# Weights and rows loaded during the delta rule, query squares and key scaling on other engines, router scores from raw rows

## What was changed

The turned rows and the first 512 columns of the z weights are loaded during the delta rule, into space that it has done with (`small`, `v_channels`). The latents are turned by TensorE between the z and query products instead of all at once; the query weights come in column groups of 384. ScalarE squares and sums the queries as it empties them, in place of VectorE; VectorE scales the keys of three groups of heads in place of GpSimd, and GpSimd the fourth during the heads. The router's scores are computed from raw x: gain is multiplied into the router's weights, the shift's share is a product of its own, and the rows' inverse roots multiply the scores in `experts`. The choice matrix is made for one pair of experts at a time, the counts are summed in 4 products instead of 20 narrower or repeated ones (10 products of 16 columns before, two records each), several tiles of `experts` have one copy instead of two, there are 4 late rooms (LATE_ROOMS = 4) instead of 1, and the transposes that bring the weighted choice round stand behind gate and up.

```diff
+    def add_apart(self, nk, nn):
+
+        i = len(self.plan)
+        self.plan.append((nk, nn, []))
+        self.slot.append(self.slot[-1])
+        self.before.append(None)
+        self.rank.append(i)
+        self.goal.append(0)
+        self.apart[i] = self.kit.counter("weights_landed_apart", 32)
+        return i
...
-    m["in_z"] = Matrix(stream, w, columns(OFF_Z, OFF_SMALL), KD)
-    m["uq"] = Matrix(stream, a["w_uq_2"][0], columns(0, HEADS * QK), 3)
+    m["in_z"] = Matrix(stream, w, columns(OFF_Z + 512, OFF_SMALL), KD, apart=[(OFF_Z, 512)])
+    m["uq"] = Matrix(stream, a["w_uq_2"][0], columns(0, HEADS * QK, 2 * QK), 3)
...
+        z_weights = [channels[:, t * D:(t + 2) * D].rearrange("p (k n) -> p k n", n=512) for t in (0, TA - 2)]
+        hT_x = small[:, :, :].rearrange("p t n -> p (t n)")[:, 0:KD * SEQ].rearrange("p (k n) -> p k n", k=KD)
+        rows_landed = kit.counter("rows_landed_early", 16)
...
+        def load_rows(sp):
+            hT, h_park, landed = rows_early
+            sp.wait_ge(given.sem, given(4))
+            sp.dma_start(hT, h_park).then_inc(landed.sem, 16)
+
+        def load_weights(sp, part):
+            dst, src, tiles = weights_early[part]
+            last_use = max(b for b in range(N) if batches[b][1] in tiles)
+            for c in chains:
+                sp.wait_ge(c.rest_ready.sem, c.rest_ready(outers(last_use) + 1))
+            sp.dma_start(dst, src).then_inc(weights_landed.sem, 16)
...
+                if b == 2:
+                    load_rows(sp)
+                if b == N - 2:
+                    load_weights(sp, 0)
+                if b == N - 1:
+                    load_weights(sp, 1)
...
-            def turn_tile(t):
-                pe.wait_ge(scaled.sem, scaled(t + 1))
-                if t == 0:
+            def turn_part(j):
+                h, t = j // TX, j % TX
+                flow.wait_taken(pe, last + j + 1)
+                if j < 2:
                     wait_kept(pe, JOBS - 1)
                 else:
-                    for side in range(2):
-                        pe.wait_ge(kept[side].sem, kept[side]((KD, JOBS - KD)[side] + t))
-                for h in range(2):
-                    for q in range(4):
-                        ins = nc.tensor.transpose(kit.ps[:, 6 + h, q * P:(q + 1) * P], normed[:, t, (4 * h + q) * P:(4 * h + q + 1) * P], kit.ident)
-                    ins.then_inc(turned.sem, 1)
-
-            def score(t):
-                for side in range(2):
-                    pe.wait_ge(kept[side].sem, kept[side]((KD, JOBS - KD)[side] + t + 1))
-                for k in range(KD):
-                    ins = nc.tensor.matmul(kit.ps[:, 4, t * E:(t + 1) * E], hT[:, k, t * P:(t + 1) * P], router[:, k, :], start=(k == 0), stop=(k == KD - 1))
+                    pe.wait_ge(kept[1 - j % 2].sem, kept[1 - j % 2]((JOBS - KD, KD)[j % 2] + j // 2))
+                for q in range(4):
+                    at = (4 * h + q) // 2 * 2 * P + q % 2
+                    ins = nc.tensor.transpose(kit.ps[:, 6 + j % 2, q * P:(q + 1) * P], x[:, t, at:at + 2 * P - q % 2:2], kit.ident)
+                ins.then_inc(turned.sem, 1)
+
+            def score(t, h):
+                j = h * TX + t
+                pe.wait_ge(kept[1 - j % 2].sem, kept[1 - j % 2]((JOBS - KD, KD)[j % 2] + j // 2 + 1))
+                for k in range(4 * h, 4 * h + 4):
+                    ins = nc.tensor.matmul(kit.ps[:, 4 + t % 2, t // 2 * E:t // 2 * E + E], hT[:, k, t * P:(t + 1) * P], router[:, k, :], start=(k == 0), stop=(k == KD - 1))
                 return ins
+
+            def score_shift():
+                pe.wait_ge(router_ready.sem, router_ready(1))
+                nc.tensor.matmul(kit.ps[:, 5, 2 * E:3 * E], kit.part("ones"), shift_sums[:, :], start=True, stop=True)
...
-            behind[last + TX + 1] = lambda: turn_tile(0)
-            behind[last + TX + 2] = lambda: (turn_tile(1), flow.wait_taken(pe, last + TX), pe.wait_ge(loaded.sem, loaded(32)), score(0))
-            behind[last + TX + 3] = lambda: (turn_tile(2), score(1))
+            behind[last + TX] = lambda: (turn_part(0), turn_part(1))
+            behind[last + TX + 1] = lambda: (turn_part(2), turn_part(3), turn_part(4))
+            behind[last + TX + 2] = lambda: (turn_part(5), score_shift(), score(0, 0), score(0, 1), score(1, 0))
+            behind[last + TX + 3] = lambda: (turn_part(6), score(1, 1), score(2, 0))
...
-            turn_tile(TX - 1)
-            score(TX - 2)
-            score(TX - 1).then_inc(scored.sem, 1)
+            score(3, 0)
+            turn_part(7)
+            score(2, 1)
+            score(3, 1).then_inc(scored.sem, 1)
...
+            step(dve, nc.vector.tensor_tensor(shifted_router[:, :, :], router[:, :, :], shift2.unsqueeze(2).broadcast_to([P, KD, E]), ALU.mult))
+            nc.vector.tensor_reduce(shift_sums[:, :], shifted_router[:, :, :].rearrange("p k e -> p e k"), AX_X, ALU.add)
+            step(dve, nc.vector.tensor_tensor(router[:, :, :], router[:, :, :], g2[:, :].unsqueeze(2).broadcast_to([P, KD, E]), ALU.mult))
+            dve.sem_inc(router_ready.sem, 1)
...
-                return [(P, nn, lambda w, j, k, t=t: (cqT[:, k, t * P:(t + 1) * P], w[:, j, :]), put_act(q[:, t, n0:n0 + nn], ACT.Copy)) for t in range(TX)]
+                def unit(t):
+                    def put(act, psum):
+                        for i in range(2):
+                            n = t * HEADS + n0 // QK + i
+                            kit.act_step(act, nc.scalar.activation(junk[:, :], psum[:, QK * i:QK * (i + 1)], ACT.Square, scale=QK ** -0.5, accum_out=msq[:, n:n + 1]))
+                        return nc.scalar.activation(q[:, t, n0:n0 + nn], psum, ACT.Copy)
+                    return P, nn, lambda w, j, k: (cqT[:, k, t * P:(t + 1) * P], w[:, j, :]), put
+                return [unit(t) for t in range(TX)]
...
-                sp.dma_start(hT[:, :, :], h_park).then_inc(turned_rows.sem, 16)
-                stream.load_ahead(sp, flow.groups[0][0] + 1, 0)
...
-                def turn_latents(pe):
-                    pe.wait_ge(c_ready.sem, c_ready(1))
-                    for i, (srcs, _) in enumerate(turns):
-                        if i >= 2:
-                            pe.wait_ge(c_taken.sem, c_taken(i - 1))
-                        for n, src in enumerate(srcs):
-                            ins = nc.tensor.transpose(turn_bank(i)[:, n, :], src, kit.ident)
-                        ins.then_inc(turned.sem, 1)
-                    pe.wait_ge(c_taken.sem, c_taken(len(turns)))
+                def turn_latents(i):
+                    if i == 0:
+                        pe.wait_ge(c_ready.sem, c_ready(1))
+                    if i >= 2:
+                        pe.wait_ge(c_taken.sem, c_taken(i - 1))
+                    for n, src in enumerate(turns[i][0]):
+                        ins = nc.tensor.transpose(turn_bank(i)[:, n, :], src, kit.ident)
+                    ins.then_inc(turned.sem, 1)
+                behind = {TX + i: lambda i=i: turn_latents(i) for i in range(3)}
+                behind |= {first_q + i: lambda i=i: turn_latents(3 + i) for i in range(4)}
                 pe.wait_ge(turned_rows.sem, turned_rows(16))
-                flow.tensor(pe, {first_q: turn_latents})
+                flow.tensor(pe, {first_q: lambda pe: pe.wait_ge(c_taken.sem, c_taken(3)),
+                                 first_kv: lambda pe: pe.wait_ge(c_taken.sem, c_taken(len(turns)))}, behind=behind)
...
-                    if u == first_kv + 10:
-                        rooted(2, msq)
+                    if u == first_kv:
+                        root(kit, msq).then_inc(roots.sem, 1)
+                    if u == first_kv + 9:
                         rooted(3, mk[:, :, 0:2])
-                    if u == first_kv + 14:
+                    if u == first_kv + 15:
                         rooted(4, mk[:, :, 2:4])
-                    if u == first_kv + 21:
+                    if u == first_kv + 22:
...
-                    ins = nc.vector.reciprocal(part, part)
+                    step(dve, nc.vector.reciprocal(part, part))
                     if g < 3:
-                        ins.then_inc(inverse.sem, 1)
-                    else:
-                        step(dve, ins)
-                        step(dve, scale_keys(nc.vector, g))
+                        step(dve, scale_keys(nc.vector, kv, mk, g))
...
-                square_means(msq, q_parts)
-                complete_keys(0)
                 dve.wait_ge(roots.sem, roots(3))
                 step(dve, nc.vector.reciprocal(msq, msq))
                 queries(0)
+                complete_keys(0)
+                queries(1)
                 invert_keys(0)
                 complete_keys(1)
-                queries(1)
+                queries(2)
                 invert_keys(1)
-                queries(2)
+                queries(3)
                 complete_keys(2)
-                queries(3)
                 invert_keys(2)
```

(97 more changed lines are left out.)

197 lines of the change are left out of this document (109 added, 88 removed).

## The computation

```python
o_dn_x, _, _ = deltanet_bidir(*deltanet_inputs(qkv_x, al_x, be_x, ...), s_fwd, s_bwd)
k_c, v_c = mla_keys_values(ckv_c, kr_c, kv_a_norm_g[i], w_ukv[i], k_norm_g[i], None)
k_x, v_x = mla_keys_values(ckv_x, kr_x, kv_a_norm_g[i], w_ukv[i], k_norm_g[i], rope)
q_x = mla_queries(cq_x, q_a_norm_g[i], w_uq[i], q_norm_g[i], rope)
o_mla_x = softmax_attention(q_x, concatenate([k_c, k_x], 2), concatenate([v_c, v_x], 2))
mix_x = merge_branches(deltanet_out(o_dn_x, z_x, dn_norm_g[i]), o_mla_x, gt_x, w_out_a[i], w_out_b[i], w_o[i])
x_mid = x + mod_x[2] * mix_x
h2 = modulate(x_mid, norm2_g[i], mod_x[3], mod_x[4])          # rms norm, gain, shift
x = x_mid + mod_x[5] * expert_choice_moe(h2, router_w[i], w_gate[i], w_up[i], w_down[i])
```

## Where the time went without the edit

| | |
|---|---|
| median of 3 runs | 3051.12 us (3040.22 to 3052.79) |
| the profiled execution | 3051.28 us |
| span of its trace | 3049.4 us |
| TensorE busy (matmul) | 2822.3 us, 93% |
| VectorE busy | 1153.6 us, 38% |
| ScalarE busy | 661.1 us, 22% |
| GpSimd busy | 295.2 us, 10% |
| read from memory | 428.21 MB |

### Profiler output for the unedited kernel

One profiled execution on the slowest core, in us unless ns is written; L12 is line 12 of the kernel. 1 busy time (PEld: TensorE's weight loads), 2 busy tenths in 40 slices (PEclk: granted clock), 3 DMA queues, 4 the chain that ended last, 5 costly groups with the idle time before them and its releaser, 6 DMA issues. The chain is left out here.

```text
span 3049.4 us, 42559 instructions
## 1 busy us (share of the span) xinstructions
PE 2822.3 (93%) x18114; PEld 1632.3 (54%) x18114; DVE 1153.6 (38%) x2249; ACT 661.1 (22%) x1512; POOL 295.2 (10%) x383
## 2 busy tenths in 40 slices
PE   7999999999898899999999797999999699999988
PEld 3344664446576455568988543664445444444443
DVE  1051461395453288626666457440012211111111
ACT  3110331112333255213333125331001000000000
POOL 0000110000010000006656202000000000000000
PEclk9999999998897899999999998999999799999999
DMA  5451014240001410101111413005211499999998
GB/s 199 173 210 55 1 62 112 83 82 31 1 1 56 178 56 31 37 24 32 38 38 31 141 35 124 1 21 208 83 55 58 190 428 426 427 427 426 427 427 355
DMA packets 129826, 441.23 MB, mean 145 GB/s; under 512 B 21430, under 2 KB 34874, under 8 KB 102113
## 3 DMA queue, kind: packets, MB, share of 16 engines
q1 hardware_dynamic: 129638, 438.50, 37.3%
HBM read 428.21 MB, written 10.26 MB: 144 GB/s over the span
## 5 line engine op out<-in xcount | busy, mean ns | idle before, releaser
L357 PE MATMUL banks<-weight_ring,rows_turned 128*128 128x512 f32 (+1 forms) x1576 | 673.1, 587 | 18.9 <-DMA weight_ring<-in_w_in 14.8
L357 PEld LDWEIGHTS banks<-weight_ring,rows_turned 128*128 128x128 f32 x1576 | 295.9, 193 | 385.2 <-issue 380.9
L2706 PE MATMUL banks<-rows_turned,weight_ring 128*128 128x512 f32 (+1 forms) x640 | 224.9, 510 | 1.3 <-PEq L1405 1.3
L4242 PE MATMUL banks<-weight_ring,chosen_turned 128*64 128x512 f32 (+1 forms) x696 | 174.5, 558 | 10.3 <-DMA weight_ring<-in_w_up 6.5
L4242 PE MATMUL banks<-expert_weights_early,chosen_turned 128*64 128x512 f32 (+1 forms) x672 | 169.3, 558 | 11.8 <-DMA expert_weights_early<-in_w_up 8.2
L2706 PEld LDWEIGHTS banks<-rows_turned,weight_ring 128*128 128x128 f32 x640 | 122.3, 191 | 95.5 <-issue 86.3
L4344 DVE TENSOR_TENSOR hidden<-hidden,banks 128x512 f32<-128x512 f32 (+1 forms) x24 | 14.0, 639 | 325.8 <-PE banks L4242 325.8
L4242 PEld LDWEIGHTS banks<-weight_ring,chosen_turned 128*64 128x64 f32 x696 | 62.3, 137 | 97.8 <-issue 94.4
L357 PE MATMUL banks<-weight_ring,branch_turned 128*128 128x512 f32 x256 | 112.3, 593 | 0.8 <-ACT branch_turned L3639 0.8
L4242 PEld LDWEIGHTS banks<-expert_weights_early,chosen_turned 128*64 128x64 f32 x672 | 60.8, 137 | 95.5 <-issue 91.8
L3079 PE MATMUL banks<-weight_ring 64*64 64x64 f32 x1920 | 83.2, 224 | 15.1 <-DVE weight_ring L3362 14.0
(11 more groups left out here) (555 smaller groups left out, 4575.8 us busy)
## 6 DMA issues: line engine op xcount, KB each, us to landing
weight_ring<-in_w_gate SPq DMA_DIRECT2D x29, 1408.0 KB, 17.1
weight_ring<-in_w_up SPq DMA_DIRECT2D x29, 1408.0 KB, 15.1
expert_weights_early<-in_w_gate SPq DMA_DIRECT2D x28, 1408.0 KB, 19.1
expert_weights_early<-in_w_up SPq DMA_DIRECT2D x28, 1408.0 KB, 16.4
expert_weights_early<-in_w_down SPq DMA_DIRECT2D x36, 1024.0 KB, 17.0
weight_ring<-in_w_down SPq DMA_DIRECT2D x35, 1024.0 KB, 17.6
weight_ring<-in_l_w_in SPq DMA_DIRECT2D x15, 2048.0 KB, 9.8
weight_ring<-in_ada_w SPq DMA_DIRECT2D x12, 2048.0 KB, 7.9
```

The source lines that it names most:

```text
L357: ins = kit.nc.tensor.matmul(self.bank(u), lhsT, rhs, start=(k == 0), stop=(k == nk - 1))
L2706: ins = nc.tensor.matmul(kit.ps[:, bank(u), 0:n], w[:, k, f * P:(f + 1) * P], hT[:, k, h0:h0 + n], start=(k == 0), stop=(k == KD - 1))
L4242: ins = nc.tensor.matmul(kit.ps[64 * s:64 * s + 64, 3 * mat + i, 0:nn], xe[:, p % 2, k0 + j, s * CAP:(s + 1) * CAP], w[s][:, j, n0:n0 + nn ...
```

## Timing with the edit

The kernel now needs 1.0% less time.

The changed kernel took 3016.8 us (median of 4 runs, 3012.5 to 3020.13), the kernel before 3050.55 us (median of 4, 3040.22 to 3052.79): a ratio of 0.9895, with a 95% interval of 0.9867 to 0.9923. That is 34 us, where 50 were forecast.

A forecast was written before the change was run, and what follows sets the result against it. The prediction took TensorE's idleness before z, VectorE ahead of the heads and transfers in the experts as bounds. Its terms, 13 − 2 + 11 + 9 + 3 + 4 + 2 + 10 = 50 us, gave about 3001 us, range 2984 to 3020.

The forecast's parts named there:

- TensorE's idleness ahead of z, 13 us back: Start of z: loading turned rows and z weights during the delta rule returns about 13 of 14.85 us of TensorE idleness.
- Turned latents behind units cost 2 us: From z to the heads: turning latents behind units costs little while VectorE has them ready; 2 us allowed.
- Then VectorE bounds: Ahead of the heads: VectorE sets the gap; moving its query squares to ScalarE shrinks it by about 11 us.
- 14 us of squares less 5 us of key scalings: Ahead of the heads: VectorE loses 14 us of query squares and takes three key scalings, about 5 us.
- Scores from raw rows, counts, choice and transposes, 9 + 3 + 4 + 2 us: Before the expert products: half of 32 score records and a wait go, 9 us; counts 3, one-pair choice 4, transposes 2.
- Three more late rooms, 10 us: Experts: three more rooms of 1.44 MB, filled while the choice runs, take 10 us off the weight stream.
- the premise that the stream keeps its 426 GB/s: Experts: transfers bound the stage at 426 GB/s, the rate at which the added rooms were priced.
- The strongest way to end slower, a pair that leaves the transfers' pace: Experts: single copies serialise each pair by over 15 us, giving about 3065 us; chance of slower 0.03.

## Review

### Why the prediction was right about the direction and 16 us too high in the gain

The main cause of the gain is the shorter way from the last mixing product to the first expert product: 54.33 us before and 36.92 after, 17.4 us less. With the changed `mix_branches` and `experts` alone, the whole kernel took 3025.07 us against 3046.4, or 21 us (12 to 26 by its interval) of the about 34 us that the whole change brought (28 in a second comparison, on another chip). Most of the rest is the start of z.

The main cause of the shortfall is a wait that the prediction did not look for. The heads start when a block of code ends, and that block holds a 2.1 MB store of x, issued behind three weight loads. Of the 18.7 us that the two traces (31.3 us apart) lack of the 50, the unmoved gap ahead of the heads is 11.0, the experts 6.4, z 3.1 and the mixing with the scores 1.7; two stages that were expected to stay took 3.5 less. The time lies in the stated range of 2984 to 3020 us, but near its upper end, with one step of 11 us that gave nothing.

- *TensorE's idleness ahead of z, 13 us back.* Right in the mechanism: 14.85 us fell to 1.26. The stage kept 9.94 of it, because the delta rule, during which the loads now run, took 3.65 us longer from its store of `small` to its last product (363.84 to 367.49). That a load there costs nothing was the part of this step that failed: in the seven traces with the early loads the stretch takes 366.7 to 370.7 us, in the three without them 363.7 to 364.0. Of the 3.65 us, 2.7 are two waits of TensorE for nothing that its timeline shows, one of which (2.31 us) came 10 us after the issue of the 2.1 MB row load. The DMA records make a late delivery of instructions likely: a 16 KB packet of the queue that the profile names "instruction" starts 10.7 us after the one before it, while the load runs, and TensorE goes on 2.45 us after its start. No run tested this by moving the load.

- *Turned latents behind units cost 2 us.* The stage from z to the heads grew by 1.99 us, with one wait of 3.53 us for VectorE among its products. In a second trace of the same kernel, with the same wait, it grew by 0.5 us. So the size is about right, and its agreement to the hundredth is chance.

- *"Then VectorE bounds", 11 us less idleness ahead of the heads.* This is the step that failed: the gap was 13.89 us before and 13.86 after. VectorE's work did shrink, and it ended at 1863.07 us in the changed kernel, 11.5 us ahead of the heads. But in the kernel before two things had ended together: VectorE at 1883.37 us, and the store, issued at 1870.47 and waited for during 12.4 us, at about 1883.45. Taking one bound away gives nothing while the other stands. Four traces show it, each with one, both or none of the two taken away:

| | store behind the weight loads | store ahead of them |
|---|---|---|
| VectorE with the squares (before) | gap 13.89 us | gap 13.89 us |
| VectorE relieved (the change) | gap 13.86 us | gap 2.91 us |

 With both taken away the gap fell by 10.95 us, which is what the prediction had put on VectorE alone. That the size agrees is in part luck: its terms, 14 us of squares less 5 us of key scalings, make 9, and they leave out a fourth key scaling (3.80 us) that VectorE also lost. In the time of the whole kernel, with the store moved, the changed kernel took 3004.6 us and without that 3017.01 on the same chip. A first run of the moved store, on another chip, had not shown it: its ratio to the kernel before was 0.9899, that of the changed kernel 0.9895; in its trace other stages were 5.7 us longer. The kernel before took 3045.7 with its store moved and 3041.07 without. The prediction read TensorE's low share around the start of the heads as VectorE's doing, and VectorE was busy for 18.98 us of 20 there. The same row showed transfers at 261 GB/s, and they were the other bound.

- *Scores from raw rows, counts, choice and transposes, 9 + 3 + 4 + 2 us.* Right in size behind the mixing: 18 forecast, 17.4 measured. From the end of the last mixing product to the end of the scores the time fell from 14.2 to 5.9 us, and the counts from 4.45 to 1.9. But half of the last 32 score records did not go away: 48 records stood behind the last mixing product before, and 40 do now. The gain there is mostly the wait for turned rows, 3.06 us, and the clock: after that wait the 32 records took 6.85 us at a granted clock of 0.50, while the 40 now take 5.17 us at 0.80 to 1.00. And the scores among the mixing products, which the sum put at nothing, lengthen that stage: by 1.1 us in the profiled run and in one more trace with this end, by 4.2 to 4.5 in the six others. In a second trace of the changed kernel the two stages together gained 13.0 us instead of 16.3; there the 16 records of the last mixing products, right behind scores, took 8.58 us at a granted clock of 0.83 instead of 7.11 at 1.00.

- *Three more late rooms, 10 us.* The mechanism was right and its size too: with one late room instead of four, the stage from the first expert product to the end took 649.87 us, with four 639.99, a difference of 9.9. But the term stood on the premise that the stream keeps its 426 GB/s, and this second step failed: it ran at 422 GB/s. With the changed end and one room the stage was 6.3 us longer than the 643.54 of the kernel before, so 3.55 us were left of the 10. A stream that takes some 640 us and moves 1.2% slower is by that about 7 us longer, which fits the 6.3.

What makes the stream slower is open. It is not the number of rooms (422 with one late room), nor how many loads are in flight (422 with nine), nor, but for 1 GB/s, the start of the rooms at a multiple of 128 bytes (423), nor the early loads (422 without them). It comes with the changed `mix_branches` and `experts`: all traces of kernels that have them show 421 to 423 over 100 us, and both kernels without them 426 to 427. Which of their parts does it was not tried.

- *The strongest way to end slower, a pair that leaves the transfers' pace.* It did not come about: TensorE was busy for 91.44 of 100 us in a stretch of the expert stage (91.04 before), at the full granted clock, with the transfers as the bound.

### What to carry to other kernels

A busy engine ahead of an idle one is a bound only if nothing else ends at the same time: before pricing its relief, list everything that the end of the block waits for, the sync engine's own waits included, and see when each of them ends. A store that a block must see landed goes ahead of loads that wait for a buffer, as soon as its data are there; in the queue behind them it is as late as they are. A load moved into a stage that seems to have room, and buffers added to a stage that transfers bound, should be priced with what they do to the stage and to the rate, since here, with a rate lower by 1.2%, 6.3 of 9.9 us were lost again.

### What the runs showed of the hardware that was not expected

- The rate of the saturated stream of experts' weights had two levels over 100 us, 426 to 427 GB/s and 421 to 423, by the code of the stage, and neither the loads in flight nor the number of rooms moved it from one to the other. The 16 DMA engines were occupied alike (100.8% of 400 us in both kernels); a packet of 11,264 bytes took 423.7 ns on average before and 428.2 after. The Trainium skill (page "Perfetto Trace Analysis", section "Roofline", in its note that over 100% of memory bandwidth is normal for a single core) says that one core alone is bounded by its 16 DMA engines at about 435 GB/s in sum; the traces agree, with 427 as the highest over 100 us.
- TensorE waited 2.31 us for the issue of its own instructions 10 us after the issue of a 2.1 MB load that no product of that stage used. All seven traces with that load have such a wait (1.2 to 2.6 us). It ends 2.4 to 2.5 us after the start of a 16 KB packet of the instruction queue, which comes 9.9 to 12.2 us after the one before; without the load that distance is 7.7 to 9.3 us, and the three traces have no such wait in the delta rule. That the load holds the packet up is likely by this, and was not tested.
- The part of the kernel ahead of all changes took from 1346.49 to 1356.69 us in the traces here, 10 us of spread with the same code. A whole-kernel difference of that size needs several runs, while differences by stage from the traces show less of it: from the store of `small` to the loads of `mix_branches` 696.31, 696.05 and 696.44 us in three kernels with the old latent attention, and 686.30 and 686.51 in two traces of the changed one. They are not free of it either: the changed kernel with one late room, which has the same code in that stretch, took 689.39.
